# The order of scores and weighted sums in TensorE's loop over attention pairs

## The chip, the cores and the metric

The kernel runs on one core of a Trainium2 chip. Its five engines are TensorE (PE, matrix products), VectorE (DVE), ScalarE (ACT), GpSimd (POOL) and SyncE (SP, which issues most DMAs). Each runs its own instruction list in order, and they wait for one another on semaphores. The metric is the device time of one execution in microseconds (us), as the median of several runs; lower is better. All times below are us unless ns is written.

## What is computed

The reference is two blocks of two layers each, over 1024 tokens of width 1024. The change lies in the first block, whose layers mix tokens in three ways side by side: a convolution, a windowed attention and a gated linear attention. Only the windowed attention matters here. Its core, cut to the essentials:

```
def one_block(args):                       # one block of 128 queries
    qn, kn, vn, mn = args                  # kn, vn: the block before, its own and the next
    s_loc = jnp.where(mn, einsum('bqhgd,bkhd->bhgqk', qn, kn), NEG_INF)
    s_ctx = einsum('bqhgd,bchd->bhgqc', qn, kc)          # 256 context keys
    s_sink = broadcast(sink)                              # one more logit per head
    p = softmax(concatenate([s_sink, s_ctx, s_loc], -1))
    return einsum('bhgqc,bchd->bqhgd', p_ctx, vc) + einsum('bhgqk,bkhd->bqhgd', p_loc, vn)
```

There are 8 query heads of 64 and 2 key heads, and 8 blocks of 128 latent tokens. In the first layer the two blocks of context tokens have queries as well, which see only the context keys. All is float32.

## The kernel before

The program is written engine by engine: each engine's instructions stand in the order in which the code lists them, and explicit semaphores order the engines against one another. No scheduler moves anything. Around the attention, PE runs the projections of the layer (lines 824 to 826), with POOL splitting each weight tile into two parts for them.

**The pairs.** The attention of a layer is a list of pairs (j, n): j is one of four groups of two query heads, n a block of 128 queries. Layer 0 has 4 x 10 = 40 pairs (n = 8 and 9 are the context queries), layer 1 has 4 x 8 = 32. A pair with n = 1 to 6 sees five blocks of 128 keys (two of context, three local), n = 0 and n = 7 see four, and n = 8 and 9 see two. "Key blocks" below means this count.

**What happens to a pair i**, and on which engine:

- *Scores* (`scores`, line 963, PE): queries times keys, for both heads, into PSUM banks 0 to 3. There is one set of these banks, so scores i+1 waits on `nmax_ready` until pair i has been read.
- *Masking* (`masked`, lines 2343 to 2350, DVE): for each head adds the mask, copies the scores out and takes the row maximum (2348), and turns it into the bias of the exponential (2350), which counts up `nmax_ready`. For n = 0 and 1 a small instruction (2343) writes the sink first.
- *Exponential* (line 1625, ACT), with its row sum; then the *reciprocal* of the sum (2359, DVE).
- *Turning* (`turn`, line 977, PE): the probabilities are transposed block by block into PSUM; waits for the exponentials of pair i and for the copies of pair i-1.
- *Copies* of the turned blocks, part by ACT (1635) and part by DVE (2368).
- *Weighing* (`weigh`, lines 991 and 996, PE): 991 spreads the reciprocals over the columns, 996 sums values times turned probabilities. It counts up `o_ready`.
- *Mixing* (`mix`, lines 2375 and 2376, DVE): multiplies the sums by the gate and by the reciprocals; waits on `o_ready`.

**The loop.** PE issues scores 0, 1 and 2 and then, for each i, turning i, weighing i-1, scores i+3 (lines 1009 to 1014). DVE's loop has, for each i: copy i, mixing i-1, masking i+3, reciprocal i+2 (lines 2383 to 2390). ACT's has: exponential of i+2 for the first head, copy i, exponential of i+2 for the second. After the loop come the last weighing and a low-rank projection (lines 806, 807).

Of the kernel before, what the change touches and what calls it, by code (L numbers as in the profile page):

```python
# [206 lines left out]
def two_mixers(nc, xT, cT, w_mod, w_in1, w_out1, vec1, vec2, vec3, sinks, gla_up,  # L207
# [69 lines left out]
    def square_buffer(n, p, d):  # L277


        acc, sq, _, _ = norm_buffers(n, p)  # L280
        if d == 0:
            return acc
        at_ = (d - 1) % 3
        return wk1[:, cv_a_at + (at_ - 1) * W1:cv_a_at + at_ * W1] if (n, p) == (0, 1) and at_ else sq
# [258 lines left out]
    def keys_of(n):  # L543

        local = list(range(max(n - 1, 0), min(n + 2, NBLK))) if n < NBLK else []
        return local + [8, 9] if n == 0 else [8, 9] + local

    def score_parts(n):


        local = [kt for kt in keys_of(n) if kt < NBLK]
        wl = len(local) * P
        if n == 0:
            return [(0, 0, wl), (wl, S, C)]
        return [(0, S, C)] + ([(C, local[0] * P, wl)] if wl else [])
# [5 lines left out]
    def turned_at(n, b):  # L561


        first = scalar_blocks(n)
        return 2048 + b * P if b < first else 3072 + (b - first) * P
# [42 lines left out]
    with block:  # L608
        @block.sync
        def _(sp):  # L610
            loaded = [0]

            def load_weights(g):
                kind, l, i, nk, _, _ = SEQ[g]
                if g >= 2:
                    sp.wait_ge(sem["w_split"], g - 1)
                src = {"in1": w_in1, "out1": w_out1, "in2": w_in2, "out2": w_out2, "up": w_ffn}[kind][l, i]
                sp.dma_start(raw[:, (g % 2) * 1024:(g % 2) * 1024 + nk * P], src)\
                  .then_inc(sem[f"raw_in{g % 2}"], 16)
# [18 lines left out]
            def load_piece(l, n, q):  # L638

                i, (_, g, ds, _) = U_PIECE[n] + q, UNITS[n]  # L640
                if i >= 2:
                    sp.wait_ge(sem["block_ready"], l * N_BLOCK + PIECE_BLOCK[i - 2] + 1)
                sp.dma_start(piece_of(n, q).rearrange("p (d c) -> p d c", c=256), down_weights(l, g, ds[2 * q], ds[2 * q] + 2))\
                  .then_inc(sem[f"piece_in{i % 2}"], 16)
# [118 lines left out]
        def _(pe):  # L763
# [130 lines left out]
            for l in layers:  # L894
# [56 lines left out]
                pairs = PAIRS[l]  # L951

                def scores(i):

                    s, (j, n) = PAIR0[l] + i, pairs[i]
                    if n == 0:
                        pe.wait_ge(sem["rope_ready"], 5 * l + 2 + j)
                    if i:
                        pe.wait_ge(sem["nmax_ready"], 2 * s)
                    for c0, k0, w in score_parts(n):  # L960
                        for g in range(2):
                            o, hs = 1024 * g + 256 + c0, slice(g * HD, (g + 1) * HD)
                            last = mm(banks[:, o:o + w], at_q[j][hs, n * P:(n + 1) * P], at_k[hs, k0:k0 + w], start=True, stop=True)  # L963
                    last.then_inc(sem["sc_ready"], 1)

                def turn(i):

                    s, (j, n) = PAIR0[l] + i, pairs[i]
                    nb = len(keys_of(n))
                    pe.wait_ge(sem["exp_ready"], 2 * s + 2)  # L970
                    if s:
                        pe.wait_ge(sem["pta_copied"], s)
                        pe.wait_ge(sem["ptd_copied"], s)
                    for g in range(2):
                        for c in range(nb):
                            o = turned_at(n, g * nb + c)
                            last = nc.tensor.transpose(banks[:, o:o + P], at_p[s % 3][:, g, 2 + c * P:2 + (c + 1) * P], ident)  # L977
                    last.then_inc(sem["pt_ready"], 1)

                def weigh(i):  # L980

                    s, (j, n) = PAIR0[l] + i, pairs[i]
                    keys = keys_of(n)
                    pe.wait_ge(sem["pta_copied"], s + 1)
                    pe.wait_ge(sem["ptd_copied"], s + 1)
                    if s:
                        pe.wait_ge(sem["mixa_ready"], s)
                    pe.wait_ge(sem["rec_ready"], 2 * s + 2)
                    for g in range(2):
                        c = 8 * (s % 4) + 6 + g  # L990
                        mm(psum[7][g * HD:(g + 1) * HD, (2 + s % 2) * P:(3 + s % 2) * P], at_col[:, c:c + 1].broadcast_to([P, HD]), ident,
                           start=True, stop=True)
                    for c, kt in enumerate(keys):
                        for g in range(2):
                            hs = slice(g * HD, (g + 1) * HD)
                            last = mm(psum[7][hs, (s % 2) * P:(s % 2 + 1) * P], at_v[:, kt * P + g * HD:kt * P + (g + 1) * HD],  # L996
                                      at_pt[s % 2][:, (g * len(keys) + c) * P:(g * len(keys) + c + 1) * P],
                                      start=c == 0, stop=c == len(keys) - 1)
                    last.then_inc(sem["o_ready"], 1)
# [8 lines left out]
                pe.wait_ge(sem["rope_ready"], 5 * (l + 1))  # L1008
                for i in range(len(pairs)):
                    turn(i)  # L1010
                    if i:
                        weigh(i - 1)
                    if i + 3 < len(pairs):
                        scores(i + 3)
                weigh(len(pairs) - 1)

                project_low_rank(proj_index(l, "lr"))
# [2113 lines left out]
```

## Time and profile before

| | |
|---|---|
| median of 3 runs | 3568.92 us (3567.48 to 3571.25) |
| profiled execution | 3568.92 us, of which the span of the trace is 3567.0 us |
| PE busy | 3401.1 us, 95% of the span |
| DVE, ACT, POOL busy | 2139.7, 1091.9, 2022.2 us |
| attention of layer 0, first scores to the next projection | 327.7 to 480.3 us |
| attention of layer 1, the same | 945.9 to 1077.1 us |

The span is the time from the first to the last instruction in the trace; the rest of the execution's time lies outside it. A busy share is an average over stages that have different limits, so what a change in one stage is worth is read in that stage: from the stretches, from the chain of waits (the work that ended last, followed back from the end), and from the instructions in order of time. In the rows, "PEclk" is the clock that TensorE was granted, as a share of its full 2.4 GHz; 0.50 is 1.2 GHz. Counts such as "x8" are instructions as the profiler records them, for some products two for each in the program.

### The profile page before, as it was taken

How to read it: one execution, taken by the hardware profiler on the slowest of the kernel's cores; microseconds unless marked ns; L12 is line 12 of the kernel's file. 1: busy time of each engine (PE TensorE's matmuls, PEld its weight loads, DVE VectorE, ACT ScalarE, POOL GpSimd, SP SyncE). 2: the span in 40 equal slices, each digit the busy share in tenths (PEclk: the TensorE clock that was granted, in tenths of full speed). 3: DMA queues.
4: the chain of work that ended last, by engine and by line, in shares of the span. 5: the costliest groups of instructions: out<-in, count | busy, mean ns of one | idle time of the engine just before them, and what ended most of it. 6: DMA issues, size and time to landing. Idle time of an engine off the chain costs nothing.

```text
span 3567.0 us, 52243 instructions
## 1 busy us (share of the span) xinstructions
PE 3401.1 (95%) x19872; PEld 2724.7 (76%) x19872; DVE 2139.7 (60%) x3077; ACT 1091.9 (31%) x1799; POOL 2022.2 (57%) x2230
## 2 busy tenths in 40 slices
PE   5999999999999999999899999998999989999997
PEld 3887788878678777887678888876787768888885
DVE  5684843559582366335766666665444486666666
ACT  4113543321363333133322222233223232222222
POOL 3342013667302478447866776766745776777774
PEclk8999999999999999999999999999999999999998
DMA  5510001331001243213211111113312411111112
GB/s 215 219 54 13 2 32 32 117 126 54 19 2 38 71 144 124 66 56 119 93 54 54 54 54 51 51 52 115 99 56 75 136 54 54 54 54 54 54 36 77
DMA packets 96776, 256.61 MB, mean 72 GB/s; under 512 B 8592, under 2 KB 34192, under 8 KB 95760
## 3 DMA queue, kind: packets, MB, share of 16 engines
q1 hardware_dynamic: 80048, 215.53, 17.8%
q10 hardware_dynamic: 16480, 37.76, 3.6%
q8 instruction: 158, 2.59, 0.3%
q14 instruction: 90, 0.74, 0.1%
HBM read 228.09 MB, written 16.78 MB: 69 GB/s over the span
## 4 chain that ended last, share of the span: by engine, by line
PE 82%; DVE 8%; POOL 5%; ACT 2%; issue 2%; DMA 1%; SPq 0%; DVEq 0%; ACTq 0%; POOLq 0%
PE banks L824 11%; PE banks L826 11%; PE banks L825 11%; PE banks L1356 7%; PE banks L1355 7%; PE banks L1354 7%; PE banks L1394 4%; PE banks L1396 4%; PE banks L1395 4%; POOL w_lo L2904 4%; PE banks L963 3%; PE banks L977 2%; PE banks L996 2%; DVE nt L2199 1%; POOL w_hi L2901 1%
## 5 line engine op out<-in xcount | busy, mean ns | idle before, releaser
L824 PE MATMUL banks<-h_hi,w_hi 128*128 128x512 f32 (+1 forms) x2160 | 839.8, 389 | 25.4 <-POOLq L2909 24.0
L826 PE MATMUL banks<-h_hi,w_lo 128*128 128x512 f32 (+1 forms) x2160 | 820.7, 380 | 0.0
L825 PE MATMUL banks<-h_lo,w_hi 128*128 128x512 f32 (+1 forms) x2160 | 816.4, 378 | 0.0
L2901 POOL CAST w_hi<-raw 128x1024 fp32r<-128x1024 f32 x198 | 230.9, 1166 | 996.4 <-PE banks L826 540.1
L2904 POOL TENSOR_TENSOR w_lo<-raw,w_hi 128x256 fp32r<-128x256 f32 x792 | 754.0, 983 | 15.9
L824 PEld LDWEIGHTS banks<-h_hi,w_hi 128*128 128x128 f32 x2160 | 408.0, 189 | 122.6 <-POOLq L2909 37.3
L825 PEld LDWEIGHTS banks<-h_lo,w_hi 128*128 128x128 f32 x2160 | 408.1, 189 | 85.5 <-issue 7.9
L826 PEld LDWEIGHTS banks<-h_hi,w_lo 128*128 128x128 f32 x2160 | 407.6, 189 | 77.3
L1394 PE MATMUL banks<-g_slot,w_hi 128*128 128x512 f32 x704 | 282.6, 401 | 24.5 <-DVE g_slot L2789 21.4
L1396 PE MATMUL banks<-g_slot,w_lo 128*128 128x512 f32 x704 | 279.8, 397 | 0.0
L1395 PE MATMUL banks<-g_slot,w_hi 128*128 128x512 f32 x704 | 278.6, 396 | 0.0
L2752 DVE TENSOR_TENSOR x<-banks,x 128x512 f32<-128x512 f32 x352 | 242.7, 689 | 33.7 <-PE banks L1396 8.5
L1354 PE MATMUL banks<-h_hi,w_hi 128*128 128x512 f32 x640 | 249.1, 389 | 3.3 <-ACT banks L2052 1.4
L1356 PE MATMUL banks<-h_hi,w_lo 128*128 128x512 f32 x640 | 252.1, 394 | 0.0
L1355 PE MATMUL banks<-h_lo,w_hi 128*128 128x512 f32 x640 | 250.8, 392 | 0.0
L2052 ACT ACTIVATE nt<-banks 128x512 f32<-128x512 f32 x160 | 95.5, 598 | 483.1 <-PE banks L1356 483.1
L2294 DVE SCALAR_TENSOR_TENSOR wk<-wk,v 128x1024 f32<-128x1024 f32 (+1 forms) x180 | 218.6, 1242 | 4.3
L3046 POOL TENSOR_TENSOR w_lo<-s,w_hi 128x256 fp32r<-128x256 f32 x240 | 207.3, 884 | 9.6
L1354 PE MATMUL banks<-t_hi,w_hi 128*128 128x512 f32 x480 | 188.0, 392 | 5.0 <-ACT banks L2052 4.6
L1356 PE MATMUL banks<-t_hi,w_lo 128*128 128x512 f32 x480 | 190.3, 396 | 0.0
L1355 PE MATMUL banks<-t_lo,w_hi 128*128 128x512 f32 x480 | 189.5, 395 | 0.0
L1447 ACT ACTIVATE nt<-x 128x512 f32<-128x512 f32 (+1 forms) x124 | 80.7, 652 | 340.8 <-DVE nt L2188 274.6
(300 smaller groups left out, 5999.2 us busy)
## 6 DMA issues: line engine op xcount, KB each, us to landing
raw<-w_in SPq DMA_DIRECT2D x118, 512.0 KB, 3.3
raw<-w_out SPq DMA_DIRECT2D x64, 512.0 KB, 3.3
pair_y<-w_ffn SPq DMA_DIRECT2D x20, 1024.0 KB, 5.0
raw<-w_ffn SPq DMA_DIRECT2D x20, 1024.0 KB, 4.9
x<-w_mod SPq DMA_DIRECT2D x16, 1024.0 KB, 6.3
wk<-residual ACTq DMA_DIRECT2D x42, 256.0 KB, 2.9
piece<-w_down SPq DMA_DIRECT2D x40, 256.0 KB, 3.0
nt<-w_down SPq DMA_DIRECT2D x40, 256.0 KB, 2.8
```

The costliest lines, as they stand in the source:

```text
L824: mm(o, wh[:, ws], hi[:, kt, t0:t0 + n], start=kt == 0, stop=False)
L825: mm(o, wh[:, ws], lo[:, kt, t0:t0 + n], start=False, stop=False)
L826: last = mm(o, wl[:, ws], hi[:, kt, t0:t0 + n], start=False, stop=kt == nk - 1)
L1354: mm(psum[bank], w_hi[:, ws], hi, start=first and kt == 0, stop=False, skip_group_check=True)
L1355: mm(psum[bank], w_hi[:, ws], lo, start=False, stop=False, skip_group_check=True)
L1356: last = mm(psum[bank], w_lo[:, ws], hi, start=False, stop=kt == 3, skip_group_check=True)
L1394: mm(bank, w_hi[:, ws], g_part(f, 0, p), start=kt == 0, stop=False)
L1395: mm(bank, w_hi[:, ws], g_part(f, 1, p), start=False, stop=False)
L1396: last = mm(bank, w_lo[:, ws], g_part(f, 0, p), start=False, stop=kt == 1)
L2752: link(V.tensor_tensor(xs, psum[DOWN_BANKS[q % 4]], xs, ALU.add))
L2901: link(G.tensor_copy(w_hi[:, sl], raw[:, sl]))
L2904: last = G.tensor_tensor(w_lo[:, piece], raw[:, piece], w_hi[:, piece].bitcast(F32), ALU.subtract)
```

## The change

In PE's loop the scores of pair i+3 are now issued ahead of the weighing of pair i-1. Nothing else differs; DVE, ACT, POOL and SP keep their programs.

```
                 for i in range(len(pairs)):
                     turn(i)
+                    if i + 3 < len(pairs):
+                        scores(i + 3)
                     if i:
                         weigh(i - 1)
-                    if i + 3 < len(pairs):
-                        scores(i + 3)
                 weigh(len(pairs) - 1)
```

In a step of the first layer with five key blocks, PE's list before reads as follows. `banks` is PSUM, `wk` holds queries, keys and values (and some probabilities), `nt` other probabilities and small columns, `x` the turned copies, `cst` the identity; brackets name the semaphores waited for.

```order
L977 MATMUL banks<-cst,nt 128x128 [waits ptd_copied,pta_copied,exp_ready]
L977 MATMUL banks<-cst,nt 128x128 x9
L991 MATMUL banks<-cst,nt 64x128 [waits mixa_ready,rec_ready,ptd_copied,pta_copied]
L991 MATMUL banks<-cst,nt 64x128
L996 MATMUL banks<-x,wk_66 64x128 x10
L963 MATMUL banks<-wk_66 128x256 [waits nmax_ready]
L963 MATMUL banks<-wk_66 128x256
L963 MATMUL banks<-wk_66 128x384 x2
```

Now the same step on PE reads:

```order
L977 MATMUL banks<-cst,nt 128x128 [waits ptd_copied,pta_copied,exp_ready]
L977 MATMUL banks<-cst,nt 128x128 x9
L963 MATMUL banks<-wk_66 128x256 [waits nmax_ready]
L963 MATMUL banks<-wk_66 128x256
L963 MATMUL banks<-wk_66 128x384 x2
L991 MATMUL banks<-cst,nt 64x128 [waits mixa_ready,rec_ready,ptd_copied,pta_copied]
L991 MATMUL banks<-cst,nt 64x128
L996 MATMUL banks<-x,wk_66 64x128 x10
```

The three rows of scores, with their wait for `nmax_ready`, have moved ahead of the three of weighing. On DVE the same step reads so in both kernels:

```order
L2368 COPY x<-banks 128x512 [waits o_ready,pt_ready]
L2375 TENSOR_TENSOR x<-banks,x 128x128 [waits o_ready]
L2376 TENSOR_TENSOR x<-banks,x 128x128 [waits dve_step]
L2348 ISA wk_66,nt<-banks,nt 128x640 [waits exp_ready,sc_ready]
L2348 ISA nt 128x1
L2350 TENSOR_SCALAR nt<-nt,nsink 128x1 [waits dve_step]
```

Here nothing moved: mixing, which waits for weighing (`o_ready`), stands ahead of masking, which waits for scores (`sc_ready`).

## Rows read from the trace of the kernel before

**Rows 1.** The page, busy us, share of the span and instructions by engine:

```profile
PE 3401.1 (95%) x19872; PEld 2724.7 (76%) x19872; DVE 2139.7 (60%) x3077; ACT 1091.9 (31%) x1799; POOL 2022.2 (57%) x2230
```

**Rows 2.** Stretches: length, busy PE, PEld, DVE, ACT, POOL, then PEclk, DMA, GB/s:

```profile
1418.00:1424.00 6.00, 4.51 (x20) 3.37 (x19) 5.57 (x5) 0.60 (x1) 5.74 (x4) 1.00 0.10 16
327.00:330.50 3.50, 1.15 (x9) 0.76 (x8) 1.53 (x6) 2.29 (x3) 3.27 (x5) 1.00 0.00 0
...
337.00:340.50 3.50, 3.23 (x14) 1.96 (x12) 2.44 (x9) 1.39 (x3) 0.00 (x0) 0.50 0.00 0
341.00:350.00 9.00, 9.00 (x91) 6.60 (x88) 6.82 (x23) 5.29 (x12) 0.00 (x0) 1.00 0.01 2
...
413.00:438.00 25.00, 25.00 (x274) 19.43 (x272) 20.67 (x78) 15.78 (x36) 0.00 (x0) 1.00 0.01 1
```

**Rows 3.** Chain of waits (start, us, what), a step with five key blocks:

```profile
424.27 1.28 PE banks L963 x8
425.55 1.24 PE banks L977 x10
426.79 0.37 PE banks L991 x4
427.16 1.09 PE banks L996 x20
428.25 1.06 PE banks L963 x8
```

**Rows 4.** Chain of waits, scores at the change from one group to the next:

```profile
402.46 1.09 PE banks L963 x8
...
405.43 1.37 PE banks L963 x8
...
408.95 1.37 PE banks L963 x8
```

**Rows 5.** Chain of waits, scores of two, weighing of four and two key blocks:

```profile
399.35 0.63 PE banks L963 x4
...
415.44 0.87 PE banks L996 x16
...
478.06 0.45 PE banks L996 x8
```

**Rows 6.** Instructions in order of time, DVE (start, us, instruction, idle before):

```profile
400.03 0.42 DVE L2348 CUSTOM_DVE_ANT_0 wk<-banks,nt 128x256 f32<-128x256 f32 x1
...
401.08 0.21 DVE L2350 TENSOR_SCALAR nt<-nt,nsink 128x1 f32<-128x1 f32 x1
...
402.51 0.29 DVE L2375 TENSOR_TENSOR x<-banks,x 128x128 f32<-128x128 f32 x1 [0.63 <-PE banks L996]
402.84 0.29 DVE L2376 TENSOR_TENSOR x<-banks,x 128x128 f32<-128x128 f32 x1
403.05 0.16 DVE L2343 TENSOR_SCALAR wk<-nsink 128x2 f32<-128x2 f32 x1
...
427.45 0.21 DVE L2350 TENSOR_SCALAR nt<-nt,nsink 128x1 f32<-128x1 f32 x1
```

**Rows 7.** Chain of waits, scores 3 and last scores, layer 0, then layer 1:

```profile
340.12 1.69 PE banks L963 x8
...
471.35 0.63 PE banks L963 x4
...
958.26 1.53 PE banks L963 x8
...
1065.85 1.06 PE banks L963 x8
```

**Rows 8.** Instructions in order of time, PE, at rests of the engine:

```profile
330.76 2.50 PE L963 MATMUL banks<-wk 64*128 64x256 f32 x8 [1.90 <-DVE nt L2350]
...
337.87 1.97 PE L977 MATMUL banks<-cst,nt 128*128 128x128 f32 x8
...
1422.43 0.51 PE L824 MATMUL banks<-h_hi,w_hi 128*128 128x512 f32 x1 [1.49 <-POOLq L2909]
```

More of the change, by code:

```diff
@@ L1010, in _ @@
                     turn(i)
+                    if i + 3 < len(pairs):
+                        scores(i + 3)
                     if i:
                         weigh(i - 1)
-                    if i + 3 < len(pairs):
-                        scores(i + 3)
                 weigh(len(pairs) - 1)
```

## The prediction

> **What bounds the kernel now.** I read the page first: TensorE (PE) is busy for 95% of the span [rows 1], so a change on PE counts unless something else is late. Then I read the stage that is edited. The table of stretches shows PE busy for 25.00 of 25 us in the middle of the first layer's attention, at a granted clock of 1.00 (2.4 GHz), with VectorE (DVE) busy for 20.67 of them [rows 2]. So PE is the bound there, but DVE has only a sixth of its time to spare. The chain of waits says the same: in a step with five key blocks it runs through PE alone, with scores 1.28, turning 1.24, and weighing 0.37 + 1.09 = 1.46 us, and the next scores follow 3.98 us after these (424.27 to 428.25) [rows 3]. At the change from one group of queries to the next the chain leaves PE: there the distance from one scores to the next is 2.97 us with four key blocks (402.46 to 405.43) and 3.52 us with five (405.43 to 408.95) [rows 4]. That is the second loop of this stage: PE writes the scores of pair i, DVE masks them and takes their maximum (line 2348 to 2350), and only then may PE overwrite the same banks with those of pair i+1. While that loop (3.52) is shorter than PE's own work (3.98), it costs nothing.
>
> **The change part by part.** No instruction is added or removed, on any engine: per pair PE still turns, weighs and scores. No DMA is issued in the loop, and ACT, POOL and SP keep their order. What moves is weighing of pair i-1 behind scores of pair i+3.
>
> (a) *PE's wait for the maxima.* Scores i+3 waits for the maximum of pair i+2. In the full step of before, turning ends at 425.55 + 1.24 = 426.79 [rows 3], but DVE's last instruction for that maximum starts at 427.45 and takes 0.21, so it ends at 427.66 [rows 6]. Weighing stood in this hole of 0.87 us and filled it. In the new order PE stands still at scores, and behind it in its queue wait weighing i-1 and turning i+1. If that were all, it would cost up to 0.87 us per step.
>
> (b) *The loop gets longer.* DVE's order is not changed: copy of the turned blocks of pair i, mixing of pair i-1 (lines 2375 and 2376), masking of pair i+3. Mixing i-1 waits for weighing i-1. That DVE does wait there in order is seen at 402.51, where mixing was held 0.63 us by weighing [rows 6]. Weighing now stands behind scores i+3. So behind the waiting mixing on DVE is queued the masking of i+3, and for that masking wait ACT's exponential of i+3 and PE's scores of i+4. The circle is: scores, weighing, mixing, masking, next scores. Each has to follow the one before, where formerly scores and masking alone formed the circle. Turning (1.24) now lies beside mixing and masking, the copies and reciprocals beside scores and weighing; all of them fit, so none of them adds to the circle.
>
> The price of a step is then the old scores-to-scores distance, plus weighing, plus mixing. Distance: 3.52 for five key blocks, 2.97 for four [rows 4]. For two key blocks it doesn't appear by itself; from scores (399.35) to the end of the last maximum (401.08 + 0.21 = 401.29) it is 1.94 [rows 5, 6], and I add 0.10 for two hand-overs, an estimate: 2.04. Weighing: 1.46 for five, 0.37 + 0.87 = 1.24 for four, 0.37 + 0.45 = 0.82 for two [rows 3, 5]. Mixing: 402.51 to 402.84 + 0.29 = 403.13, so 0.62, with a hand-over 0.63. The first two pairs of a group have a small DVE instruction more (line 2343, 0.16) [rows 6]. A full step becomes 3.52 + 1.46 + 0.63 = 5.61 instead of 3.98, or +1.63.
>
> Layer 0 has 40 pairs. Scores are issued inside the loop for pairs 3 to 39, and before, scores 3 starts in the chain at 340.12 and scores 39 at 471.35: 131.23 us for 36 distances [rows 7]. After, the first distance (no weighing yet) is 3.52. In the other 35 the scores have five key blocks 21 times, four 7 times and two 7 times: 73.92 + 20.79 + 14.28 = 108.99. The weighing in them is that of pairs 0 to 34: 22 x 1.46 + 7 x 1.24 + 6 x 0.82 = 45.72. Mixing is 35 x 0.63 = 22.05, and line 2343 is 6 x 0.16 = 0.96. Sum 177.72 + 3.52 = 181.24, or +50.0. One weighing (1.46) that lay ahead of the last scores now lies behind it: +51.5.
>
> Layer 1 has 32 pairs and none with two key blocks. Before: 958.26 to 1065.85, 107.59 us for 28 distances [rows 7]. After: 3.52 + (21 x 3.52 + 6 x 2.97 = 91.74) + (20 x 1.46 + 7 x 1.24 = 37.88) + 27 x 0.63 = 17.01 + 0.96 = 151.11, or +43.5, with the last weighing +45.0.
>
> Together +96.5. What follows (the low-rank projection, then the rest) waits on PE for the loop's end, so nothing gives this back. POOL's splitting of weights was already waiting for the attention to be over, and waits longer. The sum stands against the profiled execution, which took 3568.92 us, 1.92 more than its span and equal to the median of the runs: 3665.4.
>
> (c) *TensorE's clock.* PE now rests in each step while DVE mixes (0.63) and masks (3.52 less scores 1.37 is 2.15), except for turning (1.24): about 1.5 us, after 4 us of work. The nearest row is the rest of 1.49 us at 1422.43 [rows 8], in a stretch whose granted clock stayed at 1.00 [rows 2]. At a change of group the rest is longer, because a turning with few key blocks (0.6 us, an estimate at half of the 1.24 of five) lies beside a masking with many: about 2.1 and 2.3 us in layer 0, and with a turning of 1.0 about 1.8 and 1.95 in layer 1. The nearest row there is the start of layer 0: PE worked 1.15 us of the 3.5 up to 330.5, rested 1.90, and the scores after it took 2.50 us instead of 1.37 [rows 2, 4, 8]: the clock had fallen to 0.50 (1.2 GHz). It was still at 0.50 while PE worked 3.23 of 3.5 us to 340.5, and at 1.00 from 341 on [rows 2]. The price of a fall is one step at 1.2 GHz: scores 2.50 instead of 1.37 and weighing twice 1.46, together +2.6 on the circle. There are six changes of group (three per layer) with two long rests each, so 0 to 12 falls, 0 to +31. I take three, since in layer 1 the rests are nearer to 1.49 and each fall is followed by nearly unbroken work: +8. **Forecast: 3665.4 + 8 = 3673 us**, 2.9% slower. Between the ends of (c) it is 3665 to 3697. The terms of (b) have errors of a few hundredths per step over 62 steps, some 5 us either way.
>
> The trace has one more thing to say on (c): the clock came back at the end of a stretch of which 1.97 us were turning, that is transposes (337.87) [rows 8, 2]. The Trainium skill ("TensorE: Matmul & The Clock Gate", Part 4: PE-mode transpose) states that transposes don't count as work for the clock in the way matmuls do. By that rule the turning beside masking would be as good as a rest, and the clock would fall all through the loop, and the sum would lie at 3746 to 3826 (the first rival) instead of 3673. The row speaks against it here.
>
> **The rivals.** *The clock stays down.* If turning doesn't keep the clock up, PE's rest in each step is 2.8 us, longer than the 1.90 after which it fell [rows 8]. A step at 1.2 GHz is 5.61 + 2.6 = 8.2. For 62 steps that is +161 more, 3826; for half of them, 3746. For it speaks the fall after 1.90 us of rest, against it the clock that came back while PE was mostly turning.
>
> *Part of the new order is hidden.* If only (a) held, the loss would be at most 0.87 us for each of 62 steps, 54 us: 3623. That needs mixing to be out of masking's way. In DVE's order it isn't, and the trace shows DVE waiting for mixing in order.
>
> *Earlier scores help: the other side.* Where the loop of 3.52 and not PE sets the pace, at the changes of group, scores that stand right behind turning could start masking sooner. What it could take away there is the difference between 3.52 and PE's own work with smaller pairs, about 3.1 (scores 1.28, turning and weighing about 0.9 each, an estimate between the sizes of rows 3 and 5): 0.4 us for three steps at four places in layer 0, 5 us, or 3564. The point that decides is whether the maximum of pair i+2 is there when turning i ends, and masking i+3 needn't wait for mixing i-1. Both are the other way: 427.66 against 426.79 [rows 3, 6], and mixing stands ahead of masking in DVE's order.
>
> *The change does nothing*, because PE's scheduler would put weighing first again: the order is the program's, with waits on each first instruction, and nothing reorders it.
>
> **How the numbers follow.** My forecast, the circle of (b) with few or several falls of the clock, has a chance of 0.88. The clock low for much of the loop has 0.07, partly hidden 0.03, help 0.01, nothing 0.01. The predicted time is 3673. The range from 3658 to 3702 takes the bounds of (c) and the error of (b) on both sides, and leaves out the rivals with 0.12 and a little of the forecast's tail. 0.2% (7 us) is about what a measurement of this kernel can tell from no change. Slower by more than that: 0.88 + 0.07 + 0.03 = 0.98; within it 0.01; faster 0.01.
>
> **What would show it.** Right: the attention of layer 0 grows from 152 to some 205 us and that of layer 1 by some 45 to 50, and nothing else grows. In the table of waits, scores (line 963) wait for DVE's line 2350 about 1.5 us in nearly every step, mixing (2375) waits for weighing (996) about 2 us in each, and masking no longer waits for scores. The chain runs scores, weighing, mixing, masking in a circle, with turning off it. Full steps are 5.6 us apart. Falls of the clock, if any, stand at the changes of group. Wrong: steps near 4.9 us (mixing is not in the circle), steps near 8.2 us with a clock of 0.5 (the clock), or steps of 4.0 us with masking ahead of mixing.

## The result and the profile after

The changed kernel took 3668.94 us (median; 3661.43 to 3672.84), the kernel before on the same chip 3568.20 (3567.22 to 3571.25). The ratio is 1.0277, with an interval of 1.0261 to 1.0294: slower, 4 us below the 3673 forecast. A second measurement on another chip gave 3667.78 (3665.38 to 3670.75), 1.0277 [1.0263, 1.0292].

From the first scores to the first product of line 806, attention of layer 0 took 204.1 us (before 152.5) and that of layer 1 175.1 (before 131.1): +51.6 and +44.0 of the +100.1 by which the span of the profiled execution grew (3567.0 to 3667.1). The page of the changed kernel, with the line that answers to [rows 1] and the scores' group of instructions (busy us and mean ns, then idle time before them and its releaser), then the same group in the kernel before:

```profile
PE 3412.7 (93%) x19872; PEld 2732.1 (75%) x19872; DVE 2134.7 (58%) x3077; ACT 1091.7 (30%) x1799; POOL 2020.6 (55%) x2230
...
L963 PE MATMUL banks<-wk 64*128 64x256 f32 (+1 forms) x544 | 93.4, 461 | 98.5 <-DVE nt L2350 96.8
```

```profile
L963 PE MATMUL banks<-wk 64*128 64x256 f32 (+1 forms) x544 | 93.6, 462 | 13.9 <-DVE nt L2350 12.1 <-ACTq L1524 1.6
```

The instruction counts of all engines are those of [rows 1], and PE's busy time grew by 11.6 us only. What grew is PE's idle time ahead of the scores: 98.5 us in the whole run instead of 13.9, nearly all of it until DVE's maximum is done. Stretches of the changed kernel, columns as in [rows 2]:

```profile
425.00:440.00 15.00, 10.02 (x64) 6.74 (x66) 7.71 (x32) 5.53 (x14) 0.00 (x0) 0.77 0.01 2
448.00:460.00 12.00, 8.27 (x86) 6.11 (x84) 7.37 (x26) 5.24 (x11) 0.00 (x0) 1.00 0.00 1
```

In [rows 2] PE worked for all of 25 us in the middle of this loop. Now it works for 8.27 of 12 at the full clock, and around the change to the third group of queries the granted clock falls: 0.77 is the mean over 15 us. DVE has not become busier, 7.37 of 12. Neither engine is full, so a circle of waits sets the pace. The table of waits for layer 0's attention (who waited <- for whom: us in total, times, longest), and one line of it from the kernel before:

```profile
DVE x L2375 <- PE banks L996: 77.7, 39, 3.9
...
PE banks L963 <- DVE nt L2350: 52.5, 39, 2.2
DVE wk L2348 <- PE banks L963: 11.7, 4, 6.9
```

```profile
DVE wk L2348 <- PE banks L963: 27.2, 32, 6.9
```

Mixing waits for weighing 39 times, 2.0 us each. Scores wait for the maxima 39 times, 1.35 us each. Masking, which waited for scores 32 times before, does so 4 times, at the stage's start. The chain of waits (start, us, what) shows the circle itself, and it answers to [rows 3] and [rows 7]:

```profile
337.71 1.80 PE banks L963 x8
...
426.58 1.79 PE banks L963 x8
428.37 0.62 PE banks L991 x4
...
433.46 1.84 PE banks L963 x8
...
439.48 1.35 PE banks L963 x8
...
449.62 1.35 PE banks L963 x8
450.97 0.37 PE banks L991 x4
451.34 1.11 PE banks L996 x20
...
452.48 0.30 DVE x L2375
...
453.01 0.81 DVE wk L2348
...
455.08 0.04 issue
455.12 1.35 PE banks L963 x8
...
520.20 0.70 PE banks L963 x4
...
529.23 0.30 DVE x L2376
529.53 0.25 issue
529.78 0.44 PE banks L991 x4
...
1007.64 1.37 PE banks L963 x8
...
1128.96 1.35 PE banks L963 x8
...
1135.54 1.35 PE banks L963 x8
...
1157.13 1.13 PE banks L963 x8
```

Read the piece from 449.62 to 455.12: scores, weighing, mixing, masking, next scores. Turning (977) is not in it. The step is 5.50 us where [rows 3] has 3.98. The stretch from 426.58 is what a fall of the clock looks like in such a list: scores of 1.79 instead of 1.35, and the small product of line 991 at 0.62 instead of 0.37.

### The profile page after: what moved, and what is told of

Same layout as the page of the kernel before. It is cut to its first block, busy times and chain, and to the rows that moved or that the text cites. A ratio compares the mean times of both kernels' runs of the same rounds, so it can differ in the third digit from the quotient of the medians.

```text
span 3667.1 us, 52243 instructions
## 1 busy us (share of the span) xinstructions
PE 3412.7 (93%) x19872; PEld 2732.1 (75%) x19872; DVE 2134.7 (58%) x3077; ACT 1091.7 (30%) x1799; POOL 2020.6 (55%) x2230
## 4 chain that ended last, share of the span: by engine, by line
PE 78%; DVE 11%; POOL 5%; ACT 2%; issue 2%; DMA 1%; SPq 0%; DVEq 0%; ACTq 0%; POOLq 0%
PE banks L824 10%; PE banks L826 10%; PE banks L825 10%; PE banks L1356 7%; PE banks L1355 7%; PE banks L1354 7%; PE banks L1394 4%; PE banks L1396 4%; PE banks L1395 4%; POOL w_lo L2904 4%; DVE wk L2348 3%; PE banks L963 3%; PE banks L996 2%; DVE nt L2199 1%; POOL w_hi L2901 1%
## 5 line engine op out<-in xcount | busy, mean ns | idle before, releaser
L963 PE MATMUL banks<-wk 64*128 64x256 f32 (+1 forms) x544 | 93.4, 461 | 98.5 <-DVE nt L2350 96.8
```

## The experiments

Each experiment was timed beside the kernel before on the same chip. "Changed kernel" is the kernel after. The fillers in four of the runs are transposes of the identity into a bank that is overwritten before it is read, so those kernels compute all of the reference, with extra work for PE.

**1. Is it the circle? DVE's order swapped as well.** In the changed kernel, DVE masks i+3 ahead of mixing i-1.

```diff
                     copy_turned(i)
-                    if i:
-                        mix(i - 1)
                     if i + 3 < len(pairs):
                         masked(i + 3)
+                    if i:
+                        mix(i - 1)
```

> The changed kernel, with DVE's loop changed too: masking of pair i+3 now ahead of mixing of pair i-1. Circle theory (scores, weighing, mixing, masking): mixing and with it weighing leave the circle, which is scores and masking alone again (3.52 us), shorter than PE's own 3.98 us. Full steps of 4.0 us, scores no longer wait for line 2350 in full steps, no falls of the clock inside the loop, 3568 us within 7. Rival (scores are simply issued before the maximum is there, 0.87 us per step): still about 50 us slower than before, 3620.

Measured: 3571.16 (3565.03 to 3574.84), 1.0005 [0.9995, 1.0014]: the whole loss is gone; the two attentions took 152.2 and 132.1 us. The chain of waits of this kernel, one full step:

```profile
418.21 1.28 PE banks L963 x8
419.49 0.37 PE banks L991 x4
419.86 1.09 PE banks L996 x20
420.95 1.24 PE banks L977 x10
422.19 1.28 PE banks L963 x8
```

PE's order is the changed one (scores ahead of weighing) and the step is 3.98 again, all on PE. So scores behind turning do not by themselves cost the 0.87 us of term (a): with masking ahead of mixing, the maxima are ready in time (DVE's last instruction for them ends at 421.60, turning at 422.19). PE's new order makes the loss only together with DVE's old one.

**2. The mirror: DVE's order swapped alone**, in the kernel before, with the same edit. PE weighs ahead of scores, DVE masks ahead of mixing.

> The kernel before, with only DVE's loop changed: masking of pair i+3 ahead of mixing of pair i-1. PE still weighs i-1 ahead of scores i+3. Circle theory: weighing waits until mixing of the pair before has freed its place, so there is again a circle of four, scores, masking, mixing, weighing: 3.52 + 0.6 + 1.46 = 5.5 to 5.6 us a step, 3660 to 3675 us, as slow as the change. Rival (PE's new order is slow by itself, and DVE's order doesn't matter): as before, 3568.

Measured: 3683.72 (3679.19 to 3687.49), 1.0322 [1.0307, 1.0337], 9 us above the end of what I expected; attentions 214.1 and 180.8. The kind of result was right, the size was not. In order of time, this kernel:

```profile
456.03 1.35 PE L963 MATMUL banks<-wk 64*128 64x256 f32 x8
...
457.42 0.82 DVE L2348 CUSTOM_DVE_ANT_0 wk<-banks,nt 128x640 f32<-128x640 f32 x1 [2.39 <-PE banks L963]
...
459.72 0.29 DVE L2376 TENSOR_TENSOR x<-banks,x 128x128 f32<-128x128 f32 x1
460.27 0.44 PE L991 MATMUL banks<-cst,nt 128*64 128x128 f32 x4 [1.65 <-ACT x L1635]
...
461.73 1.35 PE L963 MATMUL banks<-wk 64*128 64x256 f32 x8
```

The circle has the same four members in the other order: scores, masking, mixing, weighing, scores. Masking, which stands ahead of mixing on DVE, rests 2.39 us for the scores. The step is 5.70. Two things differ from 5.50. Mixing ends at 460.01 and weighing starts at 460.27, a hand-over of 0.26 that my expectation had at a few hundredths. The row names ACT's copy as the releaser, but that copy is of pair i and the weighing is of pair i-1, whose copies were done before turning i. Of what weighing waits for in the program, mixing is the last to end here, so the link from mixing to weighing is read from the program's waits, not from the releaser in the row. The same 0.25 stands in the chain of the changed kernel between lines 2376 and 991 (529.53, above), where DVE's mixing is what was waited for. So it seems to belong to this hand-over; what makes it longer than the 0.04 from the maximum to scores was not tried. The other: six falls of the clock inside the two loops.

**3. What is one more instruction on DVE worth?** A copy of 128x256 between mixing and masking, in the changed kernel and in the kernel before.

```diff
                     V.tensor_tensor(m, psum[7][:, (2 + s % 2) * P:(3 + s % 2) * P], m, ALU.mult).then_inc(sem["mixa_ready"], 1)
+                    V.tensor_copy(nt[:, 3520:3776], at_mask[:, 0:256])
```

> The changed kernel with one more DVE copy of 128x256 between mixing and masking (0.2 to 0.4 us, into space that nothing reads). Circle theory: DVE stands in the circle there, so each of some 64 steps gets longer by the copy: +13 to +26 us, 3682 to 3695. Rival (DVE only waits, PE or the clock sets the step): DVE rests about 2 us a step, so nothing, 3669.

> The kernel before with the same extra DVE copy between mixing and masking as in the run that added it to the change. Circle theory: in the old order DVE rests about 0.6 us per step there and the step is PE's 3.98, so most of the copy is hidden: 0 to +5 us, 3568 to 3574. Rival (the copy costs the same wherever it stands, because DVE is the bound): +17 us, as it did in the change.

In the kernel before: 3569.01 against 3569.94, 0.9999 [0.9990, 1.0008], nothing. In the changed kernel: 3686.31 (3678.54 to 3688.73), 17.4 us more than without the copy. In order of time, the kernel before with the copy, then the changed kernel with it:

```profile
416.61 0.28 DVE L2377 COPY nt<-nt 128x256 f32<-128x256 f32 x1
417.14 0.82 DVE L2348 CUSTOM_DVE_ANT_0 wk<-banks,nt 128x640 f32<-128x640 f32 x1 [0.25 <-PE banks L963]
```

```profile
449.03 0.28 DVE L2377 COPY nt<-nt 128x256 f32<-128x256 f32 x1
449.23 0.82 DVE L2348 CUSTOM_DVE_ANT_0 wk<-banks,nt 128x640 f32<-128x640 f32 x1
```

In the first, masking still waits 0.25 us for the scores after the copy: there is slack, and the copy goes into it. In the second, masking starts as soon as the copy lets it, 0.20 after the copy's start, and the full step becomes 5.70 (5.50 + 0.20). Over 62 steps this is 12.4 us. Falls of the clock add to it: seven steps of this kernel's loops lie behind falls and take 6.3 to 6.9 us instead of 5.05 (four in layer 0) and 7.0 to 7.1 instead of 5.70 (three in layer 1). That is 10.3 us in its profiled execution, against 5.2 without the copy. Together 17.5, beside the 17.4 measured. So the place between mixing and masking is on the circle of the changed kernel and off the path of the kernel before.

**4. One layer alone.** Only layer 1 gets the new order.

```diff
-                    if i + 3 < len(pairs):
+                    if l and i + 3 < len(pairs):
                         scores(i + 3)
...
                         weigh(i - 1)
+                    if not l and i + 3 < len(pairs):
+                        scores(i + 3)
```

> The change in layer 1 alone; layer 0 keeps the old order. Circle theory: 32 pairs without two-key ones, +45 us and 0 to 3 for the clock: 3612 to 3618, all of it between the first scores of layer 1 and its low-rank projection. Rival (something shared by both layers, or a part of the loss that lies behind the attention): another share, 3590 or 3640.

Measured: 3613.68 (3609.55 to 3619.38), 1.0124 [1.0111, 1.0138]; attentions 152.2 and 175.1. Layer 1's attention takes what it takes when both layers have the new order, and layer 0's takes what it took before, so no part of layer 1's loss comes from layer 0.

**5. The clock: fillers in the loop.** 6 to 12 transposes of the identity ahead of each turning, 460 in all, so that PE is not idle while DVE mixes and masks; in the changed kernel.

```diff
+                    if i + 3 < len(pairs):
+                        for _ in range({2: 12, 4: 8, 5: 6}[nb]):
+                            nc.tensor.transpose(banks[:, 2048:2048 + P], ident, ident)
```

> The changed kernel with more work for PE: ahead of each turning inside the loop, 6 more transposes of the identity (five key blocks), 8 (four) or 12 (two), 0.75 to 1.5 us per step, whose results are overwritten by the turning. Circle theory: PE rests there anyway, so the circle stays at 5.5 us and they cost nothing; the rests shrink to below 1 us and the falls of the clock go, worth about 1 us each, 5 in the profiled run: 3660 to 3666 us with a spread under 3 us. Rival (PE's own work sets the step): some 50 us more, 3720. Rival (transposes don't keep the clock up): falls stay, 3669 with the spread as it was.

Measured: 3654.40 (3651.40 to 3656.87), 1.0240 [1.0225, 1.0255], 14.5 below the changed kernel and 6 below what I expected; the spread, expected under 3 us, is 5.5. Attentions 201.7 and 174.9. The only falls of the clock left in the attentions are those at each layer's start, which the kernel before has too. The chain of waits of this kernel at the change of group whose counterpart stands above from 426.58 to 439.48, then a stretch (columns as in [rows 2]):

```profile
427.61 1.35 PE banks L963 x8
...
432.96 1.35 PE banks L963 x8
...
437.81 1.35 PE banks L963 x8
```

```profile
448.00:460.00 12.00, 10.40 (x104) 8.05 (x104) 7.02 (x24) 5.85 (x12) 0.00 (x0) 1.00 0.01 1
```

The two steps are 5.35 and 4.85 here and 6.88 and 6.02 in the changed kernel: these two falls cost 1.53 and 1.17 us. The full step is 5.50 in both, although PE is now busy for 10.40 of 12 us: PE's work is not what the step is made of. But only some 3 us of the 14.5 lie in the attention: the five falls of the changed kernel cost 5.2 us (next section), but from the first scores to scores 3 the kernel with fillers is 3.1 us slower (13.44 and 13.27 us in the two layers, against 11.23 and 12.38), as the fillers ahead of the first turning run on the path there, at the low clock. To see whether that was chance, I ran both again, the changed kernel and the one with fillers, on another chip:

> The changed kernel once more, for its spread and a second profile. Theory that falls of the clock explain the spread of 3661 to 3673: the attention of layer 0 again 202 to 206 us, and the difference between the two profiles of this kernel lies in stretches with a clock of 0.5, inside and outside the attention. Rival (the profile of the change was a slow one): 3655.

> The changed kernel with the filler transposes once more, beside the changed kernel without them. If the fillers gain only what the falls in the attention cost, 3 to 5 us lie between the two and the rest of the 14.5 us seen was chance in other stages; if 12 to 15 us lie between them again, the fillers act outside the attention too.

Measured: 3667.78 (3665.38 to 3670.75) and 3656.43 (3655.76 to 3658.06): 11 us apart, attentions 205.4 and 175.1 against 201.6 and 175.1. So the fillers do save time outside the attention; where is told in the last section. The second profile of the changed kernel has a span of 3663.6, with falls of the clock at the same five places. Its attentions are 1.3 us longer than in the first, so the 3.5 us between the two spans lie in other stages; its mean granted clock is 0.979 instead of 0.978, which is the direction that was expected.

**6. The same fillers where PE is the bound**, in the kernel before.

> The kernel before with the filler transposes of the run on the change: 6, 8 or 12 ahead of each turning inside the loop, 460 in all, 0.125 us each. Circle theory: in the old order PE is the bound, so most of their 57 us is paid, less what PE rests at the changes of group: +45 to +55 in the attention, and if the fillers also shorten PE's pauses in the later gated-linear-attention stage of layer 1, as they did on the change (79 against 84 to 85 us), some 5 to 10 us of that come back: 3605 to 3620. Rival (fillers cost as little here as in the change): 3560.

Measured: 3609.72 (3608.59 to 3611.68), 1.0120 [1.0106, 1.0133]; attentions +25.2 and +20.4. Its chain of waits:

```profile
444.10 1.06 PE banks L963 x8
445.17 0.80 PE banks L976 x6
...
448.52 0.63 PE banks L963 x4
```

Here the six transposes (line 976) are in the chain, and the step is 4.42 instead of 3.98. The same 460 instructions lengthen the attentions by 45.6 us in the kernel before and do not lengthen them in the changed one. That is the plainest sign that PE's work sets the step in the one and not in the other.

**7. A faster kernel.** The kernel before also loses time to the clock at each layer's start ([rows 8], 2.50 instead of 1.37). Twelve transposes behind the first and the second scores of each layer:

```diff
                     scores(i)
+                    if i < 2:
+                        for _ in range(12):
+                            nc.tensor.transpose(banks[:, 2048:2048 + P], ident, ident)
```

> The kernel before, with 12 transposes of the identity after the first and after the second scores of each layer's attention, where PE rests 1.9 and 2.2 us for DVE and its clock falls to 0.50 (results overwritten later). Theory that a rest after little work lets the clock fall and that work of any kind keeps it: no fall there, the two scores take 1.37 instead of 2.5 us, 3 us less per layer, 3560 to 3566 us if nothing else moves. Rival (transposes don't keep the clock up): it falls as before, 3569.

Measured: 3558.75 (3554.95 to 3561.92) against 3567.64, 0.9974 [0.9963, 0.9984], faster than both kernels and slightly better than expected. In order of time, then a stretch:

```profile
328.00 1.53 PE L1010 MATMUL banks<-cst 128*128 128x128 f32 x12
329.96 1.35 PE L963 MATMUL banks<-wk 64*128 64x256 f32 x8 [0.43 <-DVE nt L2353]
```

```profile
327.00:330.50 3.50, 3.06 (x25) 2.45 (x26) 2.12 (x7) 2.39 (x4) 3.19 (x5) 1.00 0.00 0
```

The scores take 1.35 us instead of 2.50, and the granted clock stays at 1.00 where [rows 2] has 0.50. The attentions are 2.7 and 2.4 us shorter. That is 5.1 of the 8.9; the interval allows 5.7 to 13.2. Between the profiled executions of the two kernels lie 7.1 us, of which the stage of the last section has another 1.4.

## Why the prediction was right, step by step

- **The mechanism (b) was right.** The circle of scores, weighing, mixing and masking is the chain of the changed kernel. Swapping DVE's order too (experiment 1) takes the loss away, swapping it alone (2) makes the same kind of loss, and a copy inside the circle (3) costs 0.20 us in each step. Where mixing and masking stand in the same order on DVE as weighing and scores on PE, the two chains run side by side. Where the orders differ, each pair's four operations run one after the other.
- **The size of (b) was 5.6 us too large.** A full step is 5.50 instead of 5.61. From mixing's start to masking's start I took 0.63, the two mixing instructions and a hand-over end to end; it is 0.53 (452.48 to 453.01), as DVE starts an instruction before the one ahead has ended. The trace of before showed this too, at 402.84 and 403.05 [rows 6]. From scores 3 to the last scores I worked out 181.24 and 151.11. Measured are 337.71 to 520.20 = 182.49 and 1007.64 to 1157.13 = 149.49; without the falls (next point) 178.4 and 148.4.
- **The clock (c): kind and place right, number and price off.** Falls stand at or right behind changes of group, behind rests of 1.7 to 2.2 us, and not in the full steps, whose rest is 1.46. The length of the rest alone does not decide: two equal rests, at the first and the second change of group of layer 0, had no fall and a fall behind them (rows below), and in layer 1 only the last of three rests of 1.74 had one. And there are five, four in layer 0 and one in layer 1, where I took three, and each costs less than 2.6: in layer 0 1.53, 1.17, 0.63 and 0.81 against the same kinds of step with fillers, in layer 1 1.07 (from 1128.96 to 1135.54 the step is 6.58, against 5.51). Together 5.2 instead of 8. I had priced a whole step at half clock. The rows from 426.58 show scores of 1.79, not 2.50: the clock fell while the scores ran. In the second profile the same five cost 6.7.

  ```profile
  376.27 1.35 PE L963 MATMUL banks<-wk 64*128 64x256 f32 x8 [1.91 <-DVE nt L2350]
  ...
  426.58 1.79 PE L963 MATMUL banks<-wk 64*128 64x256 f32 x8 [1.91 <-DVE nt L2350]
  ```

- **Sum.** 104.5 us forecast for the attentions, less 5.6 and 2.8, is 96.1; measured 95.6.
- **"Nothing else grows"** was stated too firmly. The rest of the span grew by 4.5 us in the first profile of the changed kernel and shrank by 0.3 in the second. Two executions of one kernel differ by that much. In the first it was luck for the forecast: the terms were 8.9 us too large, and the total missed by 4 only because the rest grew.
- **Rivals.** The clock did not stay down: in the full steps it is at 1.00 with PE working 8.27 of 12 us, turning included. In experiment 7 twelve transposes, with nothing else on PE between two scores, kept the granted clock at 1.00 where it falls to 0.50 without them. The rule in the Trainium skill ("TensorE: Matmul & The Clock Gate", Part 4: PE-mode transpose), by which transposes don't count as busy for the clock in the way matmuls do, does not hold here for these float32 transposes, which the trace records as MATMUL. Part (a) alone, at 3623, would give steps of at most 3.98 + 0.87 = 4.85; they are 5.50, and experiment 1 has scores behind turning without a loss. Help from earlier scores, at 3564, was to come at the changes of group; the two steps there, 2.97 and 3.52 before [rows 4], take 5.09 and 5.35 even where the clock does not fall (experiment 5).

## What to carry to other kernels

When two engines pass two chains of work to and fro in program order, swapping two steps on one of them can join the chains into one circle; read each engine's order together with the other's, and if one is changed, change the other too. The new step is worked out from the chain of waits as the sum of the members, start to start, for DVE's instructions overlap here by about 0.1 us (449.03 + 0.28 against 449.23). In the circle of this case, PE's extra work that fitted into its rests did not lengthen the full step (experiment 5), while one small copy on DVE within the circle cost 0.20 us in every step (experiment 3).

## What the runs showed of the hardware

The fillers in the attention shorten another stage. In the gated linear attention of layer 1 (lines 1041 to 1091) PE stops without waiting for anything that the profile shows. The chain of waits of the kernel before, and of the changed kernel with fillers:

```profile
1163.10 1.83 issue
...
1166.39 2.55 issue
```

```profile
1253.44 2.24 issue
```

The first has two pauses, of 1.83 and 2.55 us, the second one of 2.24. From the last product of line 1041 to the last of 1091 the kernel before takes 83.9 us, and the changed kernel 85.4 and 85.5. With fillers in the loop it takes 79.5 and 79.3, and the kernel before with loop fillers 80.0; in the kernels of experiments 1, 3, 4 and 7, which have no fillers in the loop, it takes 82.5 to 87.8. The program of this stage is the same in all. What differs is the number of PE instructions ahead of it, and the pauses stand at other places of the instruction list.

The granted clock differs too. Behind the two pauses it falls, behind the one it does not (columns as in [rows 2]; the kernel before, then the changed kernel with fillers):

```profile
1166.50:1173.50 7.00, 4.56 (x34) 3.55 (x35) 2.50 (x1) 2.37 (x2) 0.00 (x0) 0.53 0.18 66
```

```profile
1256.00:1263.00 7.00, 7.00 (x154) 5.62 (x137) 4.74 (x2) 2.73 (x3) 0.26 (x1) 1.00 0.22 76
```

Over the whole stage it is 0.97 or 0.98 in the three runs with loop fillers, 0.95 in the kernel before, 0.92 and 0.94 in the changed kernel, and 0.90 where the stage takes longest (87.8). So the stage loses in two ways: in the pauses, which are 2.1 us shorter with fillers (2.24 against 1.83 + 2.55), and behind them at the low clock. An estimate of the second is 83.9 us times the 0.03 by which the granted clock is lower, 2.5 us. The two come to 4.6, beside the 4.4 between 83.9 and 79.5.

What makes the pauses is not shown. The trace has one hint: a DMA queue of the kind "instruction" (q8) moves 158 packets of 16 KB in the kernel before and 162 with the 460 transposes more, so it seems to bring PE its instructions, and such a packet is under way in each of these pauses (from 1162.3, 1166.1 and 1252.7). No run changes that alone, so the cause stays open. Of the 14.5 and 11 us that the fillers save, some 6 are found here and some 3 to 4 in the attentions; the rest is in no one place.

The other surprise is the price of a hand-over from DVE to PE: 0.04 us from the maximum to scores, 0.25 us from mixing to weighing, in the same kernel (455.08 and 529.53 in its chain).
